# Pacing weight loads by the projections alone, and planning ScalarE's rstd operations first

### Which function is being tuned?

```python
h = rms_norm(x, g_pre_mix)
z = h @ w_in + b_in          # c_q, c_kv, k_r | fq, fk, fv, f_logit | ga, gb
# A: latent attention, 8 heads, keys 64 + 32 rotary
c_q, c_kv = rms_norm(c_q, g_q), rms_norm(c_kv, g_kv)
o_mla = causal_softmax(q_mla @ k_mla.T * 96**-0.5) @ v_mla
# B: forgetting attention, 8 heads of 64
F = cumsum(log_sigmoid(f_logit))
o_fox = causal_softmax(fq @ fk.T / 8 + F_t - F_s) @ fv
merged = sigmoid(ga) * (o_mla @ w_o_mla) + sigmoid(gb) * (o_fox @ w_o_fox)
x = x + rms_norm(merged @ w_out, g_post_mix)
u = rms_norm(x, g_pre_mlp) @ w_ff1
return x + rms_norm(square(relu(u)) @ w_ff2, g_post_mlp)
```

### What does the change do?

A matmul task becomes the pace of later GpSimd loads only if it belongs to the "y" stream (projections, merge, output projection); the `qk` and `pv` tasks of attention, and the MLP's, no longer do. And ScalarE's tasks whose names end in `_rs` (two operations each, a logarithm and an exponential, for the reciprocal root of the norms) get a planned time 100,000 ns earlier, so that the simulation takes them first among the tasks that are ready.

```diff
     def pe(self, cost, *task, stream="y"):
         self.tasks.append((self.now, "pe " + stream, task, cost))
         self.now += cost
-        self.last = task
+        if stream == "y":
+            self.last = task
 
     def on(self, eng, lag, *task):
...
         elif name == "y_add":
             cost = 1400 if eng == "dve" else 2350
-        self.tasks.append((self.now + lag, eng, task, cost(*ix) if callable(cost) else cost))
+
+        ahead = 100000 if eng == "act" and name.endswith("_rs") else 0
+        self.tasks.append((self.now + lag - ahead, eng, task, cost(*ix) if callable(cost) else cost))
```

### What does the profiler show before the change?

The page is one execution under the profiler, slowest core; times in us unless marked ns, Lnnn a source line. Parts: engine busy times, 40 slices in busy tenths (PEclk is TensorE's granted clock), DMA queues, the critical chain, the costliest instruction groups (busy, mean ns, idle before and its releaser), DMA issues.

```text
span 2165.0 us, 50786 instructions; the slowest of 8 cores (2148.3 to 2165.0 us)
## 1 busy us (share of the span) xinstructions
PE 1930.9 (89%) x18332; PEld 1130.4 (52%) x18534; DVE 809.1 (37%) x1668; ACT 1324.7 (61%) x1872; POOL 357.5 (17%) x416
## 2 busy tenths in 40 slices
PE   5787887899999999869989898889888989999998
PEld 2444664465666565545556555555555434444443
DVE  5666656455554465333302042153221721011111
ACT  4444653577777777557888988887998221212131
POOL 8112110011100021010002011112000312222221
PEclk9999998999999999989999999999999989999999
DMA  7796874478665465463347546836641362020201
GB/s 163 204 229 163 202 188 124 103 169 192 152 179 137 133 166 142 121 133 118 104 138 171 130 131 181 187 127 172 154 138 47 109 208 78 20 78 20 72 7 58
DMA packets 148810, 289.53 MB, mean 134 GB/s; under 512 B 29180, under 2 KB 93591, under 8 KB 145624
## 3 DMA queue, kind: packets, MB, share of 16 engines
q1 hardware_dynamic: 138562, 255.80, 41.8%
q0 software_dynamic: 8800, 29.84, 8.8%
q10 hardware_dynamic: 1206, 0.63, 0.1%
HBM read 240.88 MB, written 83.56 MB: 150 GB/s over the span
## 4 chain that ended last, share of the span: by engine, by line
PE 65%; ACT 16%; DMA 7%; issue 6%; DVE 4%; SPq 1%; ACTq 0%; POOL 0%; DVEq 0%; another core or an unknown queue 0%; POOLq 0%
PE yb L1051 19%; ACT PT L1463 14%; PE sp L1186 13%; PE oa L1209 7%; PE sp L1051 7%; PE sp L1255 5%; PE oa L1051 3%; PE oa L1255 3%; PE yb L1255 2%; PE yb L1232 2%; DMA KTf<-kfst_k 2%; DMA QTm<-sgst 2%; ACT PD L1463 1%; DMA VV<-Vm 1%; PE yb L1073 1%
## 5 line engine op out<-in xcount | busy, mean ns | idle before, releaser
L1463 ACT ACTIVATE PT<-sp 128x1024 bf16<-128x1024 f32 x960 | 934.1, 1021 | 236.3 <-PE sp L1186 215.4
L1186 PE MATMUL sp<-QQ,KT 96*128 96x512 bf16 (+12 forms) x3328 | 634.9, 300 | 81.0 <-ACT PT L1463 51.4
L1209 PEld LDWEIGHTS oa<-VV,PT 128*128 128x128 bf16 x7680 | 356.4, 97 | 191.4 <-issue 14.9
L1209 PE MATMUL oa<-VV,PT 128*128 128x65 bf16 x7680 | 392.8, 194 | 11.3 <-DVE rd L1686 7.0
L1186 PEld LDWEIGHTS sp<-QQ,KT 96*128 96x128 bf16 (+1 forms) x3328 | 223.7, 98 | 192.4 <-issue 130.5
L1051 PE MATMUL sp<-h2T,wff 128*128 128x512 bf16 x625 | 141.4, 379 | 0.8
L1051 PE MATMUL yb<-hTo,wG 128*128 128x512 bf16 x479 | 118.2, 389 | 16.7 <-DVE sgst L1332 14.8
L1850 POOL COPY hTo<-hT 128x256 bf16<-128x256 bf16 x64 | 53.4, 859 | 455.2 <-DVE hT L1332 298.9
L1475 ACT ACTIVATE rl<-sp 128x512 bf16<-128x512 f32 x80 | 47.6, 597 | 106.6 <-PE sp L1051 99.5
L1051 PE MATMUL yb<-wfv,hT 128*128 128x512 bf16 x408 | 100.4, 388 | 9.0 <-DVE sgst L1332 3.6
L1463 ACT ACTIVATE PD<-sp 128x512 bf16<-128x512 f32 (+3 forms) x256 | 93.1, 443 | 24.1 <-PE sp L1191 21.4
(11 more groups left out here) (339 smaller groups left out, 2487.7 us busy)
## 6 DMA issues: line engine op xcount, KB each, us to landing
xt<-xb SPq DMA_DIRECT2D x64, 512.0 KB, 5.6
VV<-Vm SPq DMA_DIRECT2D x40, 520.0 KB, 5.5
VV<-Vf SPq DMA_DIRECT2D x40, 520.0 KB, 4.3
KT<-KTm SPq DMA_DIRECT2D x80, 256.0 KB
KT<-KTf SPq DMA_DIRECT2D x80, 256.0 KB
KT<-KR SPq DMA_DIRECT2D x80, 128.0 KB
Vf<-vst SPq DMA_DIRECT2D x16, 520.0 KB, 6.0
Vm<-vmst SPq DMA_DIRECT2D x16, 520.0 KB, 7.4
```

Source lines behind the costliest of these rows:

```text
L1186: i = e.matmul(SP[sp][:, off:off + N], lhsT=KT[0:dk, n % NKV, (kb % 16) * 128:(kb % 16 + 1) * 128], rhs=QQ[0:dk, u % NQ, c0:c0 + N], start ...
L1209: i = e.matmul(OA[a][:, s * 65:(s + 1) * 65], lhsT=p128, rhs=VV[:, n // 2 % NVV, vo:vo + 65], start=new, stop=(last and blocks == 1))
L1463: i = e.activation(out=dst, in_=src, func=AF.Exp, scale=float(96 ** -0.5) if pr < 4 else 0.125)
```

### How long did it take before?

| | before |
|---|---|
| time, median of 3 runs | 2168.48 us (2164.97 to 2168.63) |
| profiled execution: its time, and span of its slowest core | 2166.86 us, 2165.0 us |
| busy: TensorE, ScalarE, VectorE, GpSimd | 89%, 61%, 37%, 17% |
| chain that ended last: TensorE, ScalarE, DMA | 65%, 16%, 7% |
| 930 to 950 us: TensorE busy, granted clock | 18.05 of 20 us, 1.00 |
| 950 to 965 us: TensorE busy, granted clock | 1.05 of 15 us, 0.60 |
| 965 to 985 us: TensorE busy, granted clock | 19.67 of 20 us, 0.87 |
| ScalarE busy, 1000 to 1600 us | 86 to 90%, by stretches of 100 or 200 us |

### What happened to the run time?

Change in run time: +0.72%.

| | before | changed |
|---|---|---|
| time, median of 4 runs each | 2166.72 us (2161.04 to 2168.63) | 2190.46 us (2170.48 to 2205.37) |
| profiled execution: its time, span of its slowest core | 2166.86, 2165.0 us | 2170.48, 2168.9 us |
| mean span of its eight cores | 2156.0 us | 2152.1 us |
| busy, slowest core: TensorE, ScalarE, VectorE, GpSimd | 89, 61, 37, 17% | 90, 61, 37, 16% |

The medians differ by 1.1%. The ratio of the changed kernel to the one before is 1.0072, with a 95% interval of 1.0037 to 1.0108: slower.

A forecast was written before the change was run, and what follows sets the result against it. Where the change acts, TensorE was taken as the limit, kept from work mainly by stores and loads sharing the DMA engines. Sum: -12 - 2 + 2 + 2 = -10 us, so 2158 us, range 2145 to 2172.

The forecast's parts named there:

- The burst of loads, broken up: Near 950 us: burst falls from eleven loads to about four, sgst store from 18.41 to some 6 us; -12, clock -2.
- 2 us for transfers that fall elsewhere: Casts and weight loads moved earlier, beside the projections' own stores, were to cost some 2 us there.
- 2 us because ScalarE stands at early rstd operations: In-order ScalarE, already standing 12.0 us there for VectorE's sums, was to stand about 2 us more.
- The way to the other side: ScalarE's 12.0 us wait at rstd operations doubles, store's delay moves to another store: about 2180 us; slower given 0.18.

### Why was the prediction wrong?

The prediction was 2158 us, faster; measured were 2190.46 us against 2166.72 before and a ratio of 1.0072 (1.0037 to 1.0108). The main cause is the half of the change that was priced at 2 us: the rstd operations of the output stage (W_rs after the output projection, h2_rs ahead of the MLP), planned first. With W_rs, h2_rs and y_rs (the MLP's own) alone put back at their planned times, the kernel takes 2154.58 us (ratio to before 0.9927, interval 0.9909 to 0.9945) and on a second chip 2160.00 us (0.9940). y_rs has next to no part in it: the time behind the last exponential, where it runs, is 492.6 us with it first and 491.9 with it put back.

- **The burst of loads, broken up, expected to give 12 us and 2 more of clock: right, and undersized.** Beside eleven loads in one burst a store had taken 18.41 us, and TensorE had stopped for 13.9 us. With projection pacing they leave in fours and ones, the store takes 3.58 us, and the stretch around it (450th to 560th of ScalarE's 1216 attention exponentials) takes 139 us instead of 160. The Trainium skill, "DMA: Bandwidth & Descriptors", section "Issuing engines are not separate DMA queues", has all DMAs share and interleave on the same engines; both the stretched store and a key load of 26.65 us beside four 1 MB weight loads, in the kernel before with W_rs and h2_rs alone planned first, agree.
- **2 us for transfers that fall elsewhere: undersized.** With the output-stage rstd operations put back, the stretch from the 560th to the last exponential takes 689 us against 682, so 7 us are given back by the pacing together with the projections' rstd operations. That the moved transfers take them is not shown.
- **2 us because ScalarE stands at early rstd operations: the size was about right, the step was wrong.** Its wait for VectorE's sums there grew from 12.0 to 15.5 us. What the sum left out is that the order is simulated: an earlier rstd operation lets what waits for it come earlier in the order, on all engines. The merge and output-projection work of blocks 0 to 2, which had filled attention until 1015 of its 1088 groups (batches of score matmuls with their exponentials), was over after 907. From that follow two costs. In the profiled execution the crowded middle loses more than the emptier end wins, with ScalarE busy only 36.92 of 50 us and the clock at 0.90 from 1200 to 1250 us: 699 us from the 560th exponential to the last, against 689 with those operations put back. In that crowded part TensorE's clock stood at half for 30 us on the mean core, against 9 with them put back; half of the difference, some 10 us, is an estimate of the most that this costs, and it is as large as the loss. That alone would still have left the mean core 4 us ahead of before (2152.1 against 2156.0 us).
- **What made it slower is the clock of single cores, not in the sum at all.** Attention alone, 173 us instead of 69, keeps TensorE about 86% busy. In 10 of 13 executions of the changed kernel at least one core had a mean granted clock of 0.92 to 0.965, against none in 40 of the kernel before, and the time is that of the slowest of eight cores. The one such core that was traced fell to half clock (1.2 of 2.4 GHz) 4 us into that stretch, at a stop of TensorE of 1.6 us, stayed for 72 us and lost 20 us to the other cores; that execution took 2173.41 us and lost little by it, since a core that did not fall was nearly as late. With W_rs and h2_rs first and the old pacing, TensorE stopped for 8 to 18 us on every core as the stretch began, on the slowest for a late key load; all eight cores fell, for 68 to 232 us, and the median was 2255.63 us.
- **The way to the other side** was priced at about 2180 us. That it lies near the 2190 measured is luck: its cause was another one, ScalarE's wait at the rstd operations doubled and the store's delay moved on to another store. The wait grew by 3.5 us, and no such store (of sgst) took over 6.2 us.

What is not settled is what makes a core fall. The length of the stretch sets what a fall can cost, but does not decide on it: with the pacing alone it is 69 us long and 53 of 152 cores had a low clock, with the projections' rstd operations first too it is as long and none of 68 had. With superfluous matmuls in the long stretch fewer cores were low, 7 of 84 against 16 of 88, which can be chance, and they did not end. The place is shown where there is a trace: all 15 falls of over 30 us, in ten traces of eight cores, began 4 to 16 us after attention was left alone. That the untraced low cores of the changed kernel fell there too is inferred from their mean clocks, not seen.

### What carries over to other kernels?

Where a host simulation fixes the order of all engines, price a changed priority by where it puts the work behind it (here 1015 to 907 of 1088 groups), not by the length of the operation moved; the orders can be compared before anything runs. Work that fills a stretch bound by another engine is worth keeping for its end. And a time that is the slowest of eight cores is set by the rare core: look at the clock and span of each core in every execution before judging a mean gain.

### What did the runs show of the hardware that was not expected?

A half clock can stay while TensorE is busy. With W_rs and h2_rs first and the old pacing, the slowest core's clock stood at 0.50 for 229 us in one piece, and TensorE was busy 99.24 of the 100 us from 1600 us. The Trainium skill, "TensorE: Matmul & The Clock Gate", section "What's actually happening", has activity release the throttle; the measurement differs, though a busy share in the profile is not TensorE at its peak. On six of that kernel's eight cores the full clock came back only when attention ended.

A quarter of a microsecond may go with it. Two kernels whose TensorE order is the same from the end of the key and value projections on differ at one spot of the lonely stretch: with the pacing alone TensorE waits 0.91 us for one exponential, 2 to 3 us before its clock falls (first fence, core 5), and with the projections' rstd operations first 0.63 us at the same matmul (second fence, core 0).

```profile
1611.44 0.59 PE L1187 MATMUL sp<-QQ,KT 70*128 70x512 bf16 x2 [0.91 <-ACT PD L1464]
```

```profile
1609.82 0.59 PE L1189 MATMUL sp<-QQ,KT 70*128 70x512 bf16 x2 [0.63 <-ACT PD L1466]
```

On all 16 traced cores of the pacing alone this wait is 0.90 to 0.91 us, and six of them fell, each 2 to 3 us behind it. On all 16 of the other kernel and all 8 of the kernel before it is 0.63, and none fell there. It was not tried whether this wait is the cause.
